# Every fourth dot row of two token tiles on GpSimd and ScalarE, a reordered load queue, and part of the one-hot x matrices on ScalarE

**Profile.** How to read it: one execution, slowest core, us unless ns; L and a number is a source line. 1 busy time by engine, 2 the same in 40 slices (tenths; PEclk the granted TensorE clock), 3 DMA queues, 4 the chain that set the end, 5 groups by cost and what they waited for, 6 DMA issues and landing times.

```text
span 2199.7 us, 18595 instructions
## 1 busy us (share of the span) xinstructions
PE 1807.6 (82%) x5999; PEld 1250.2 (57%) x5999; DVE 1583.4 (72%) x3419; ACT 454.1 (21%) x1089; POOL 973.3 (44%) x787
## 2 busy tenths in 40 slices
PE   5977964777877876974558999999965699999999
PEld 2453841346665633653555666666655566666666
DVE  0561779857677756899998987878769956666664
ACT  1122020121222212777440000000046500000000
POOL 0000016525454554562785675566622454444452
PEclk9957977877777788986668999999987899999999
DMA  4503338787786668974889999999954499999998
GB/s 161 174 18 126 123 106 304 253 276 253 221 275 213 205 233 319 315 229 141 272 277 380 392 409 409 409 409 409 407 213 156 143 410 409 409 409 409 409 409 324
DMA packets 234729, 628.03 MB, mean 286 GB/s; under 512 B 62911, under 2 KB 75475, under 8 KB 234624
## 3 DMA queue, kind: packets, MB, share of 16 engines
q0 software_dynamic: 110592, 402.70, 49.6%
q1 hardware_dynamic: 118248, 216.79, 27.0%
q10 hardware_dynamic: 5792, 7.34, 1.0%
HBM read 613.85 MB, written 13.14 MB: 285 GB/s over the span
## 4 chain that ended last, share of the span: by engine, by line
PE 64%; DVE 27%; ACT 3%; DMA 2%; issue 2%; POOL 1%; SPq 1%; ACTq 0%; DVEq 0%; PEldq 0%; POOLq 0%
PE ps L1296 40%; DVE rows L1998 10%; PE ps L1052 6%; PE ps L1242 5%; DVE arena L1832 3%; PE ps L1136 3%; PE ps L1108 2%; PE ps L1282 2%; PE ps L1222 2%; DVE arena L2035 2%; DVE arena L2029 1%; POOL rows L988 1%; DVE arena L2048 1%; DMA arena<-in_x_prompt_dram 1%; DMA rows<-in_peer_u_dram,idx 1%
## 5 line engine op out<-in xcount | busy, mean ns | idle before, releaser
L988 POOL DMA_INDIRECT rows<-in_peer_u_dram,idx x640 | 841.7, 1315 | 1035.4 <-DVE dots L1998 558.6
L1296 PE MATMUL ps<-arena 128*128 128x512 f32 x2048 | 885.0, 595 | 12.8 <-DMA arena<-in_peer_v_dram 10.1
L1998 DVE CUSTOM_DVE_ANT_0 rows<-rows,h_rows 128x1024 f32<-128x1024 f32 x640 | 758.6, 1221 | 170.4 <-DMA rows<-in_peer_u_dram,idx 166.3
L1296 PEld LDWEIGHTS ps<-arena 128*128 128x128 f32 x2048 | 605.2, 296 | 291.6 <-issue 17.2
L1282 PE MATMUL ps<-arena 128*128 128x128 f32 x768 | 136.4, 338 | 111.5 <-ACT arena L1638 111.4
L2048 DVE SCALAR_TENSOR_TENSOR arena<-rows,dots,arena 128x1024 f32<-128x1024 f32 x128 | 164.4, 1284 | 82.8 <-DMA rows<-in_peer_v_dram,idx 81.9
L988 POOL DMA_INDIRECT rows<-in_peer_v_dram,idx x128 | 127.5, 996 | 160.4 <-DVE arena L2048 141.5
L1052 PE MATMUL ps<-arena 128*128 128x512 f32 x400 | 181.8, 614 | 13.8 <-DVE gates L1982 12.5
L1282 PEld LDWEIGHTS ps<-arena 128*128 128x128 f32 x768 | 121.8, 243 | 123.9 <-issue 123.9
L1242 PE MATMUL ps<-arena 128*128 128x256 f32 (+1 forms) x512 | 157.7, 466 | 2.3 <-ACT arena L1524 2.3
L1052 PEld LDWEIGHTS ps<-arena 128*128 128x128 f32 x400 | 78.1, 198 | 108.7 <-issue 94.2
(11 more groups left out here) (191 smaller groups left out, 1470.1 us busy)
## 6 DMA issues: line engine op xcount, KB each, us to landing
arena<-in_peer_v_dram SPq DMA_DIRECT2D x256, 512.0 KB, 6.8
arena<-in_w_in_dram SPq DMA_DIRECT2D x10, 2048.0 KB
arena<-in_peer_wq_dram SPq DMA_DIRECT2D x8, 2048.0 KB
rows<-in_peer_u_dram,idx POOLq DMA_INDIRECT x640, 8.4
arena<-in_w_out_dram SPq DMA_DIRECT2D x4, 2048.0 KB
arena<-in_cache_k_dram SPq DMA_DIRECT2D x64, 128.0 KB, 7.6
arena<-in_cache_v_dram SPq DMA_DIRECT2D x32, 256.0 KB, 5.3
arena<-in_x_prompt_dram SPq DMA_DIRECT2D x8, 512.0 KB, 7.1
```

What stands on the lines that cost most here:

```text
L988: nc.gpsimd.indirect_dma_start(rows[:, (row + k) % SLOTS, :], None, table[0], bass.IndirectOffsetOnAxis(ap=idx[:, n * GRP + k:n * GRP + k ...
L1296: ins = pe.matmul(bank(2 * s + half), coefs[:, s, :, i], vring[:, n % VRING, 512 * half:512 * (half + 1)], start=(i == 0), stop=False, ski ...
L1998: v.tensor_tensor_reduce(rows[:, r % SLOTS, :], rows[:, r % SLOTS, :], h_rows[:, e % 2, :], 1.0, 0.0, ALU.mult, ALU.add, dots[:, n * GRP + ...
```

**Old kernel.**

| What | Value |
|---|---|
| Median of 3 runs | 2199.19 us |
| Profiled execution | 2201.41 us, its span 2199.7 us, mean granted PE clock 0.872 |
| PE matmul busy | 1807.6 us (82%) |
| VectorE busy | 1583.4 us (72%) |
| ScalarE busy | 454.1 us (21%) |
| GpSimd busy | 973.3 us (44%) |

**Reference program.**

```python
h = rmsnorm(x)                               # norm1
q, k, v, a, gate = split(h @ w_in)           # 1024 -> 2560
att = stick_breaking(q, k, v)                # 8 heads of 64, causal; the samples also over a cache of 512
c = swish(layernorm(dwconv31(glu(a, gate)))) # 512 channels
x = x + concat(att, c) @ w_out
# _peer, per token, on h = rmsnorm(x):
s = top16(h @ peer_wq against peer_keys)     # per head and half: 128 scores
eidx, g = top16 of the 16 x 16 sums, softmax # 8 heads x 16 experts
act = gelu(einsum('thkd,td->thk', peer_u[eidx], h))
y = x + einsum('thk,thkd->td', g * act, peer_v[eidx])
```

**Modification.** The fourth row of each dot group of the first two tiles (64 of the 640 rows) is multiplied by GpSimd, after it has issued the next group's gathers, and summed by ScalarE one dot item later; a slot so used is counted by `product_summed` instead of `rows_used`. The first two x tiles go ahead of parameters and weights in SyncE's queue, and the late parameters behind the first weight block. The load of the h rows of the fourth tile moves behind the first four chunks of peer_v. The x matrices of the second tile's odd quads, and of every fourth quad of tiles three and four, are made by ScalarE with two activation steps (Abs, Relu) in place of VectorE's comparison; Abs takes scale -1, so that the negated picks of tile one are no longer made.

```diff
...
 SLOTS = 8
 XQ = 3
 LAG_FROM = 1
+SHARED_GROUPS = 2 * NGRP
 BY_ACT = 3
 NEG = -3.0e38
 MASKED = -1.0e30
...
         out.append(("coef", 1))
     out += [("split", 1), ("turnpicks", 1)]
     build(0)
-    out.append(("peerload", 3))
     beside = left.index((LAST, 2))
     late = {}
     for u in PASSES[1][1:]:
...
     taken = 0
     for i in range(NKEY):
         out.append(("chunk", 0, i))
+        if i == VRING - 1:
+            out.append(("peerload", 3))
         n = beside * (i + 1) // NKEY - beside * i // NKEY
         for _ in range(n):
             for u in late:
...
         def picks_of(e):
 
             return late_picks[:, e % 2, :, :] if e else early_picks
+
+        def x_by_act(it):
+
+            return it[1] == 0 or (it[2] % 2 == 1 if it[1] == 1 else it[2] % 4 == 3)
 
         def one_hot_slot(it):
 
...
         rows_in = [sem("rows0_in"), sem("rows1_in")]
         row_in = [sem(f"row_slot{k}_in") for k in range(SLOTS)]
         rows_used = sem("rows_used")
+        product_made = sem("product_made")
+        product_summed = sem("product_summed")
         gelu_done = sem("gelu_done")
         coefs_made = sem("coefs_made")
         split_done = sem("split_done")
...
 
             return u_row(n) + GRP
 
+        def is_summed(r):
+
+            return r < SHARED_GROUPS * GRP and r % GRP == GRP - 1
+
+        def summed(n):
+
+            return min(n // GRP, SHARED_GROUPS)
+
+        def wait_rows(eng, n):
+
+            eng.wait_ge(rows_used, n - summed(n))
+            if summed(n):
+                eng.wait_ge(product_summed, summed(n))
+
         def added(g):
 
             return v_row(g) + GRP
...
             def load_peer_rows(e):
 
                 if e >= 2:
-                    sp.wait_ge(rows_used, dotted(NGRP * (e - 1) - 1))
+                    wait_rows(sp, dotted(NGRP * (e - 1) - 1))
                 wait_pass_stored(sp, slot_in_pass[ORDER[e]][0])
                 if e == 3:
                     sp.wait_ge(build_mm, built(quads[2 * QUADS - 1]))
...
                 kind = it[0]
                 if kind == "setup":
                     load_x(xusers[0])
+                    load_x(xusers[1])
                     load_params()
-                    load_late_params()
                 elif kind == "norm":
-                    if it != xusers[0] and it not in early_x:
+                    if it not in xusers[:2] and it not in early_x:
                         load_x(it)
                 elif kind == "wload":
                     load_w(it[1])
+                    if it[1] == 0:
+                        load_late_params()
                 elif kind == "proj":
                     store_proj(it)
                 elif kind == "kturn":
...
                     stream(ENTRIES * it[1] + it[2])
                 elif kind == "xadd":
                     stream(ENTRIES * it[1] + NKEY + it[2])
-            sp.wait_ge(rows_used, added(NGRP - 1))
+            wait_rows(sp, added(NGRP - 1))
             sp.dma_start(tile_of(y_prompt, y_sample, ORDER[LAST]), y_last).then_inc(y_last_out, 16)
             sp.wait_ge(y_last_out, 16)
             for k in range(2):
...
 
                 for k in range(GRP):
                     if row + k >= SLOTS:
-                        pool.wait_ge(rows_used, row + k - SLOTS + 1)
+                        old = row + k - SLOTS
+                        if is_summed(old):
+                            pool.wait_ge(product_summed, summed(old + 1))
+                        else:
+                            pool.wait_ge(rows_used, old + 1 - summed(old + 1))
                     nc.gpsimd.indirect_dma_start(
                         rows[:, (row + k) % SLOTS, :], None, table[0],
                         bass.IndirectOffsetOnAxis(ap=idx[:, n * GRP + k:n * GRP + k + 1], axis=0)
                     ).then_inc(row_in[(row + k) % SLOTS], 16)
+
+            def product(n):
+
+                r = u_row(n) + GRP - 1
+                e = n // NGRP
+                pool.wait_ge(rows_in[e % 2], 16 * (e // 2 + 1))
+                pool.wait_ge(row_in[r % SLOTS], 16 * (r // SLOTS + 1))
+                nc.gpsimd.tensor_tensor(rows[:, r % SLOTS, :], rows[:, r % SLOTS, :], h_rows[:, e % 2, :],
+                                        ALU.mult).then_inc(product_made, 1)
 
             for e, u in enumerate(ORDER):
                 pool.wait_ge(pick_done, nth(("pick", slot_in_pass[u][0], u)))
                 for g in range(NGRP):
                     n = NGRP * e + g
                     gather(peer_u, n, u_row(n))
+                    if n < SHARED_GROUPS and g:
+                        product(n - 1)
+                    if n < SHARED_GROUPS and g == NGRP - 1:
+                        product(n)
                     if e == LAST and g:
                         gather(peer_v, n - 1, v_row(g - 1))
             gather(peer_v, NT * NGRP - 1, v_row(NGRP - 1))
...
                 use("exp ln")
                 nc.scalar.activation(te, te, ACT.Exp).then_inc(pick_exp, 1)
 
+            def sum_product(n):
+
+                r = u_row(n) + GRP - 1
+                act.wait_ge(product_made, n + 1)
+                nc.scalar.activation(rows[:, r % SLOTS, :], rows[:, r % SLOTS, :], ACT.Copy,
+                                     accum_out=dots[:, r:r + 1]).then_inc(product_summed, 1)
+
             def gelu(e):
 
-                act.wait_ge(rows_used, dotted(NGRP * (e + 1) - 1))
+                if NGRP * (e + 1) <= SHARED_GROUPS:
+                    sum_product(NGRP * (e + 1) - 1)
+                wait_rows(act, dotted(NGRP * (e + 1) - 1))
                 use("gelu")
                 d = dots[:, e * PICKS:(e + 1) * PICKS]
                 nc.scalar.activation(d, d, ACT.Gelu).then_inc(gelu_done, 1)
...
             def gelu_group(g):
 
                 n = NGRP * LAST + g
-                act.wait_ge(rows_used, dotted(n))
+                wait_rows(act, dotted(n))
                 d = dots[:, n * GRP:(n + 1) * GRP]
                 nc.scalar.activation(d, d, ACT.Gelu).then_inc(gelu_done, 1)
 
             def last_rows():
 
                 u = ORDER[LAST]
-                act.wait_ge(rows_used, dotted(NGRP * (LAST - 1) - 1))
+                wait_rows(act, dotted(NGRP * (LAST - 1) - 1))
                 act.dma_start(h_rows[:, LAST % 2, :], h2_dram[u]).then_inc(rows_in[LAST % 2], 16)
 
             def load_y_last():
...
                         wait_pass_stored(act, 1)
                     nc.scalar.copy(picks_of(it[1]).rearrange("p w t -> p (w t)"),
                                    build_bank(it)[:, 0:3 * P]).then_inc(build_ev, 1)
-                    if it[1] == 0:
-                        act.wait_ge(build_ev, n)
-                        then(nc.scalar.mul(picks_of(0)[:, 1, :], picks_of(0)[:, 1, :], -1.0))
                     return
                 _, e, q = it
                 if e == 2 and q == 0:
...
                 m = quads.index(it)
                 if q == 0:
                     act.wait_ge(build_ev, built(("turnpicks", e)))
-                if e == 0:
+                if x_by_act(it):
                     if m >= XQ:
                         act.wait_ge(build_mm, built(quads[m - XQ]))
                     x = one_hot_slot(it)[:, 0, :, :]
                     for t in range(4):
-                        ins = nc.scalar.activation(x[:, t, :], iota_f[:, :], ACT.Abs,
-                                                   bias=picks_of(0)[:, 1, 4 * q + t:4 * q + t + 1])
+                        ins = nc.scalar.activation(x[:, t, :], iota_f[:, :], ACT.Abs, scale=-1.0,
+                                                   bias=picks_of(e)[:, 1, 4 * q + t:4 * q + t + 1])
                     then(ins)
                     then(nc.scalar.activation(x, x, ACT.Relu, scale=-1.0, bias=1.0))
 
...
                     pick(it)
                 elif kind == "gelu":
                     gelu(it[1])
+                elif kind == "dots" and it[1] < 2:
+                    if it[2]:
+                        sum_product(NGRP * it[1] + it[2] - 1)
                 elif kind == "dots" and it[1] == LAST:
                     gelu_group(it[2])
                 elif kind == "turnpicks":
...
                     dve.wait_ge(rows_in[e % 2], 16 * (e // 2 + 1))
                 for k in range(GRP):
                     r = u_row(n) + k
+                    if is_summed(r):
+                        continue
                     dve.wait_ge(row_in[r % SLOTS], 16 * (r // SLOTS + 1))
                     v.tensor_tensor_reduce(rows[:, r % SLOTS, :], rows[:, r % SLOTS, :], h_rows[:, e % 2, :],
                                            1.0, 0.0, ALU.mult, ALU.add,
...
                     dve.wait_ge(build_mm, built(quads[m - XQ]))
                 x, y = one_hot_slot(it)[:, 0, :, :], one_hot_slot(it)[:, 1, :, :]
                 first, second, c = (picks_of(e)[:, w, t0:t0 + 4] for w in range(3))
-                if e:
+                if not x_by_act(it):
```

(2 more changed lines are left out.)

**After the run.** The kernel now needs 2.2% more time.

The changed kernel takes 2247.21 us (median of 4 runs, 2246.72 to 2248.29) against 2199.23 us before on the same chip: a ratio of 1.022, 95% interval 1.0203 to 1.0237. The profiled execution took 2247.17 us, its span is 2245.4 us, its mean granted PE clock 0.858. The forecast was 2153 us.

What follows compares the result with a forecast made beforehand. The prediction took each of the five places the change touches to be bound by something else. Its gains, 7 + 17 + 8 + 5 + 9 = 46 us, gave 2153 us, range 2125 to 2180 us.

Steps and rivals of the forecast that it cites:

- Second x tile ahead of the weights: Kernel start: 3 MB instead of 5 MB stands before the first matmul, so projections begin some 7 us earlier.
- A quarter of the dots off VectorE: From 300 to 960 us: about 27 us of the dots' 110 us leave the chain, 10 taken back, 17 gained.
- ScalarE and the gathers waiting for products: Attention and gathers: waits of 1.5 us for each of 64 groups, 96 us, give 2239 us; slower by over 0.2%: 0.06.
- Half of tile two's x matrices on ScalarE: Build of tile two, VectorE 90% busy: 11 us off VectorE, ScalarE near its limit; 8 us gained.
- A quarter of the x matrices of tiles three and four on ScalarE: Build of tiles three and four: 11 us off a VectorE that isn't full; 5 us gained.
- First V chunk: Before the first V chunk: PE's 9.5 us wait goes with four chunks ahead of the h rows; 9 us gained.

**Why the prediction was wrong.**

The main cause of the slowdown is GpSimd's product. While GpSimd multiplies a row with h (2.43 us each, 64 times), VectorE's instructions that read two operands from SBUF stand still, so that what was meant to relieve VectorE loaded it. Of these, 34 began during a product, 25 dots among them; all 34 ended after the product, the dots 1.08 or 1.09 us after it. With GpSimd's products alone left out, and ScalarE's 64 sums kept, the kernel took 2171.89 us instead of 2247.21, and the mean dot in the second pass went back from 1518 to 1223 ns. With GpSimd's products kept and ScalarE's sums and waits left out it still took 2231.46 us, with a dot of 1467 ns.

The account of VectorE's busy time says the same. It went from 1583.4 to 1602.7 us, though 64 dots and 32 x matrices had left it, and it was 1493.4 us when only the products were left out: they added 109 us, 1.7 us for each. (Taking off 64 dots of 1.22 us and 32 matrices of 0.68 us one by one would give 119 us, but each instruction overlaps the next a little.) So a product that takes 2.43 us of GpSimd to save 1.22 us of VectorE cost VectorE more than it saved; VectorE was 59% to 90% busy in each 100 us between 400 and 1000 us.

The Trainium skill, SBUF — State Buffer, section "SBUF: two separate sides", says that VectorE and GpSimd share one pair of ports under an exclusive lock, and that a VectorE instruction with two SBUF inputs takes part in it against a GpSimd instruction that reads SBUF; "the other fully blocks". The trace agrees: the dot that began 0.2 us into a product of 2.53 us took 3.37 us instead of 1.22, and ended 1.08 us after the product. The convolution taps (475 to 616 ns) and the comparison of the one-hot y matrices (680 ns before, 1064 ns after) have two such inputs and grew too. The copies of cache keys from PSUM to SBUF (685 ns) have one input, outside SBUF; four of them began during a product and took 0.69 us each, as ever.

Of the 54 instructions with one input that began during a product, 53 took what they take elsewhere, to 0.02 us. The exception has one small input in SBUF, a shift of 128x64 integers: it began 0.24 us into a product of 2.51 us and took 2.32 us instead of 0.19. So two SBUF inputs aren't the only way to be held up; why this one was, and the others weren't, no run here tests.

Point by point, against what was forecast:

- **Second x tile ahead of the weights: 7 us forecast, 12 to 17 measured.** The mechanism was right. Projections began at 16.9 instead of 29.2 us, and attention of the second pass began 13.6 us earlier (15.2 with the dots back on VectorE, 16.9 with the x matrices of tiles three and four back as well). The term was sized from the bytes of x and weights in proportion; 1.2 MB of late parameters, and 1.8 us in which the queue issued them, also stood ahead and were left out.
- **A quarter of the dots off VectorE: 17 us gained forecast, 43 us lost measured.** This step failed. Its first half was sound: the forecast took a quarter of the dots' 110 us on the chain, 27 us, for the gross gain, and with the rows gone and no product made the second pass was 20 us shorter than with all dots on VectorE (27.6 us by the medians of the two kernels). But GpSimd's work was priced only as time of GpSimd and of the gathers behind it, and with ScalarE's sums 10 us were taken back. It was time of VectorE as well: 63 us of the second pass went when the product went.
- **ScalarE and the gathers waiting for products,** named as the way to the other side at 1.5 us for each group and 2239 us. The time came near, by the wrong mechanism: taking away ScalarE's sums and waits gave back only 15.8 us in all, though the profile puts 132 us of ScalarE's idle time down to products and 176 us of GpSimd's down to sums. Most of that idle time was on engines that had nothing urgent behind it. Nor did the gathers come later to VectorE: over the whole kernel its dots waited 167.6 us for gathered rows, and 168.5 us without products.
- **Half of tile two's x matrices on ScalarE: 8 us forecast, 5.6 measured.** That build went from 117.0 to 102.0 us, of which the first V chunk's wait is 9.4 us. No run put these matrices back alone, and the build takes 100.8 to 103.6 us from run to run, so the 5.6 us are good to some 2 us.
- **A quarter of the x matrices of tiles three and four on ScalarE: 5 us gained forecast, 33 us lost measured.** This step failed too. It took room on VectorE, which "isn't full", for room in the stage, and put ScalarE's own time at nothing. The average holds whole blocks of dots, in which ScalarE has nothing to do. Between those blocks ScalarE was busy 19.4 of 20.5 us already. Each x matrix takes it 1.3 us of Abs and 0.6 of Relu, and 16 of them lengthened ScalarE's busy time there from 93.4 to 125.2 us and the build from 141.0 to 174.1 us. With these matrices alone back on VectorE the build took 142.2 us and the kernel 2221.26 us. PE's matmuls in it were longer too (352 instead of 305 ns, at a granted clock of 0.75 instead of 0.84) and came back with them (310 ns, 0.82), so part of the 33 us may have gone through PE; no run separates that.
- **First V chunk: 9 us forecast, 9.4 measured.** PE's wait before the first stream went from 10.12 to 0.68 us.

The three sound parts together are worth 29 us: with both losing parts undone the kernel took 2170.55 us, 0.9854 of before (0.9826 to 0.9882). The change lost these 29 us and 48 more.

What stays open is the exact split of the 63 us between VectorE's standstill and GpSimd's queue, which without products is also 2.4 us shorter per group. VectorE's 109 us of added busy time, and its unchanged wait for gathered rows, show which is the larger, not the exact share.

**What to carry to other kernels.**

Price work moved to GpSimd on VectorE too: if VectorE runs instructions with two SBUF inputs at the same time, what is left of GpSimd's instruction comes on top of theirs. Here that was 1.7 of 2.43 us per product on average, for 1.22 us saved. Such a move pays where VectorE is idle, or busy with instructions that aren't held up, for most of that time. Before giving an engine more work in a stage, cut out of the trace the dense stretch between its waits (20 us here) and read its busy share there; the average of the stage (ScalarE 66% here) said room where there was none. Reordering a queue so that what gates the first matmul comes first gave 12 us or more for moved lines of code, and added no work to any engine.

**What the runs showed of the hardware.**

- GpSimd multiplied two 128x1024 float32 tiles in 2.35 to 2.99 us (median 2.36), twice VectorE's 1.22 us for product and sum together. Of the 27 that began during a dot of VectorE, 23 took 2.51 us or more, so GpSimd waits too; in the other four it was the dot that gave way, and took 3.77 to 4.05 us.
- VectorE's dot was never over 1.30 us before the change and reached 4.05 us with products beside it; the 524 dots that met no product stayed at 1.29 us or less. Without products its longest was 1.29 us again. The gathers that GpSimd issues were there in both, so issuing them doesn't hold up this instruction.
- ScalarE's sum over a row of 1024 took 1.06 us plus 0.19 us to read the accumulator, 64 times the same, products or not: it was never held up the way VectorE was.
